# The SSM branch's output projection moved from the merge stage into the attention stages, in plain fp32

### What is the reference?

```python
def ssm_branch(u, h0_re, h0_im, lw):      # -> out = z * sigmoid(z @ w_glu + b_glu), states
    ...

def layer_back(h, outs, ng, so, mg, p_l, lw):
    o_c, o_s, o_w = outs
    o = ng[..., 0:1] * o_c + ng[..., 1:2] * o_s + ng[..., 2:3] * o_w
    a = o.reshape(b, t, ATT_WIDTH) @ lw['w_att_br']          # 512 x 1024
    s = so @ lw['w_ssm_br']                                  # 512 x 1024
    h = h + (mg[:, :, 0] * a + mg[:, :, 1] * s) @ lw['w_o']  # 1024 x 1024
    f = rmsnorm(h, lw['ffn_norm'])
    h = h + (silu(f @ lw['w_ffn_gate']) * (f @ lw['w_ffn_up'])) @ lw['w_ffn_down']
    g = sigmoid(rmsnorm(h, lw['ple_norm']) @ lw['w_ple_gate'])
    return h + g * (p_l @ lw['w_ple'])
```

### What does the change do?

The `ssm` groups leave the merge stage, and with them the split of `zsu` and half of each `att` weight slab. `branch(p)` makes half (272 columns) of one of the eight output blocks with four plain fp32 matmuls, into one PSUM bank (bank 7 for p < 10, bank 3 from then on); `branch_take(p)` multiplies it on VectorE with the gate into the gate's own place, so that there is one part at a time. Parts 0 to 9 stand on TensorE at the end of the prompt's steps 5 to 14, and their takes on VectorE at the end of steps 6 to 15; parts 10 to 15 stand at places in the sample's attention. The weights of the branch come by loads of their own, the gates in two interleaved sets, and the slabs of the merge stage are asked for in another order. Because bank 7 is taken, the turned probabilities alternate between banks 4 and 5. The sample's scores against the new tokens go to bank 7 - tile instead of bank 3, with the waits that this needs.

```diff
@@ -144,9 +144,7 @@
         for m in range(2):
             group(("glu", 2 * s + m), [(w, k * 256 + m * P, P, k) for k in range(4)])
     for c in range(KC):
-        w = slab("att", c)
-        group(("att", c), plain_steps(w, 4))
-        group(("ssm", c), [(w, 512 + k * P, P, k) for k in range(4)])
+        group(("att", c), plain_steps(slab("att", c), 4))
     for c in range(KC):
         group(("wo", c), plain_steps(slab("wo", c), KC))
     for m in range(KC):
...
@@ -351,7 +350,7 @@
         Psb = uT_flat[:, 0:8 * T].rearrange("p (m a b) -> p m a b", m=2, b=T)
         PTs = [ar(2048, 4, T), ar(11968, 4, T)]
         PTc = ar(14144, TILES, 2, P)
-        PT_BANKS = (4, 5, 7)
+        PT_BANKS = (4, 5)
         csum = ar(4748, 64)
         cs, ce = [ring[:, s, :].rearrange("p (a b) -> p a b", b=32) for s in (5, 6)]
 
...
@@ -376,6 +375,9 @@
         PS_ = ar(14656, 1056)
         Qb = ar(15712, DB, 32)
         bias_turned = ar(MG0, 8, P)
+        gate_of = [ar(MG0 + KC * TT * q, KC, TT) for q in range(2)]
+        ssm_w_at = [20736 + 512 * c for c in range(6)] + [19136, 20736 + 512 * 5]
+        ssm_w = [ar(o, 4, P) for o in ssm_w_at]
         open_blocks = small[:, 55:71]
 
         hT = ar(0, KC, TT)
...
@@ -558,6 +561,11 @@
 
         def out_of(name):
             return taken[pair_of[name]], use_of[name]
+
+        def branch_out(p):
+
+            c, h = p // 2, p % 2
+            return bank(7 if p < BESIDE_PROMPT else 3)[:, 0:HT], slice(h * HT, (h + 1) * HT), c
 
         def keys_turned(b):
 
...
@@ -759,11 +768,16 @@
                               bass.AP(bias_line.tensor, DT - 1, [[SHIFTS * LPITCH, HEADS], [LPITCH, DT], [1, PAST + DT]])).then_inc(S["biasS_in"], 16)
 
             eng.wait_ge(S["gate_moved"], 256)
-            def gates_back(q, n):
-                eng.dma_start(gate_mix[:, q:q + n, :], gate_spill[:, q * TT:(q + n) * TT].rearrange("p (a b) -> p a b", b=TT)).then_inc(S["gate_moved"], 16)
-
-            for q in range(2, 16, 7):
-                gates_back(q, 7)
+            def gates_back(odd, c, n, arrived):
+                src = gate_spill.rearrange("p (c q n) -> p q c n", q=2, n=TT)[:, odd, c:c + n, :]
+                eng.dma_start(gate_of[odd][:, c:c + n, :], src).then_inc(S[arrived], 16)
+
+            gates_back(1, 0, KC, "odd_gates_in")
+            for c in range(6):
+                load_branch(c)
+            eng.wait_ge(S["s_taken"], 64)
+            eng.wait_ge(*past("branch_w_in", 16 * 6))
+            load_branch(6)
             eng.wait_ge(S["tb_done"], 12)
             window("cache_k_win", kwin, 1, "kwin_in")
             eng.wait_ge(S["tb_done"], 24)
...
@@ -771,16 +785,23 @@
                 load_slab(n)
             eng.wait_ge(S["ss_done"], 2)
             window("cache_v_win", vwin[1], 1, "vwin_in")
+            eng.wait_ge(*past("branch_done", 12))
+            eng.wait_ge(*past("branch_w_in", 16 * 7))
+            load_branch(7)
             eng.wait_ge(S["sexp"], 4)
-            gates_back(0, 2)
+            gates_back(0, 0, 5, "even_gates_in")
             eng.wait_ge(S["so_done"], 1)
             load_slab(35)
+            load_slab(36)
+            eng.wait_ge(*past("branch_done", 16))
+            eng.wait_ge(*past("even_gates_in", 16))
+            gates_back(0, 5, 3, "even_gates_in")
             eng.wait_ge(S["so_done"], 2)
+            load_slab(37)
             eng.wait_ge(S["so_taken"], 4)
+            load_slab(38)
             eng.wait_ge(S["h_moved"], 16)
             eng.dma_start(arena[:, 0:KC * TT], h_spill).then_inc(S["h_moved"], 16)
-            for n in range(36, 38):
-                load_slab(n)
             def load_gate(c):
                 eng.dma_start(w_set[0 if c == 0 else 1 + (c - 1) % 2][:, 0:SLAB].rearrange("p (k n) -> p k n", k=KC),
                               gate_w[:, :, P * c:P * c + P]).then_inc(gate_in[c % 2], 16)
...
@@ -941,7 +962,7 @@
                 eng.wait_ge(S["pt_done"], t + 1)
                 if q == 0 and m >= 2:
                     eng.wait_ge(S["o_done"], m - 1)
-                eng.activation(PTs[m % 2][:, q, 0:W], bank(PT_BANKS[t % 3])[:, 0:W], ACT.Copy).then_inc(S["pt_copied"], 1)
+                eng.activation(PTs[m % 2][:, q, 0:W], bank(PT_BANKS[t % 2])[:, 0:W], ACT.Copy).then_inc(S["pt_copied"], 1)
 
 
         @block.scalar
...
@@ -1525,6 +1545,14 @@
                     x = Psb[:, m % 2, q, 0:P * (i + 1)]
                     eng.tensor_scalar(x, x, inv[:, q:q + 1], None, ALU.mult).then_inc(S["probs_ready"], 1)
 
+            def branch_take(p):
+
+                out, cols, c = branch_out(p)
+                if p == 0:
+                    eng.wait_ge(*past("odd_gates_in", 16))
+                eng.wait_ge(*past("branch_done", p + 1))
+                eng.tensor_tensor(gate_of[1][:, c, cols], gate_of[1][:, c, cols], out, ALU.mult).then_inc(S["branch_taken"], 1)
+
             def take_o(i):
                 eng.tensor_copy(oT[:, :, i * P:(i + 1) * P], bank(6).rearrange("p (a b) -> p a b", b=P)).then_inc(S["o_taken"], 1)
 
...
@@ -1820,6 +1848,8 @@
                 if g == 1 and m > 4:
                     eng.wait_ge(S["o_done"], 4 * (m // 4))
                     take_o(tile_of(m - 4))
+                if 5 < m <= 5 + BESIDE_PROMPT:
+                    branch_take(m - 6)
             norm_probs(15)
             eng.wait_ge(S["o_done"], 16)
             take_o(0)
...
@@ -1905,30 +1935,36 @@
                     dst = oT[r, :, T + 16 * tile:T + 16 * tile + 16].rearrange("p g (b t) -> p b g t", t=DT)
                     eng.tensor_copy(dst, src).then_inc(S["so_taken"], 1)
 
+            branch_take(10)
             sample_blocks(0)
             sample_choice(0)
             sample_blocks(1)
+            branch_take(11)
             sample_scores(0)
             sample_blocks_out(0)
             sample_sums(0)
             sample_choice(1)
+            branch_take(12)
             sample_scores(1)
+            branch_take(13)
             sample_blocks_out(1)
             sample_sums(1)
+            branch_take(14)
+            branch_take(15)
             sample_out(0)
             sample_out(1)
 
-            for k in range(KC):
+            for k in range(4):
                 eng.wait_ge(S["in_high"], k + 1)
                 tt(mixed_lo[k], mixed_in[k], f32(mixed_hi[k]), ALU.subtract).then_inc(S["in_split"], 1)
-            eng.wait_ge(S["gate_moved"], 304)
+            eng.wait_ge(*past("branch_taken", 16))
             for c in range(KC):
-                for q, nm in enumerate(("att", "ssm")):
-                    x = gate_mix[:, 2 * c + q, :]
-                    eng.wait_ge(*done((nm, c)))
-                    eng.tensor_tensor(halves(x), halves(x), both(pair_of[(nm, c)]), ALU.mult).then_inc(taken[pair_of[(nm, c)]], 1)
-                eng.wait_ge(*out_of(("ssm", c)))
-                tt(mT[:, c, :], gate_mix[:, 2 * c, :], gate_mix[:, 2 * c + 1, :], ALU.add).then_inc(S["mixed"], 1)
+                x = gate_of[0][:, c, :]
+                eng.wait_ge(*past("even_gates_in", 16 if c < 5 else 32))
+                eng.wait_ge(*done(("att", c)))
+                eng.tensor_tensor(halves(x), halves(x), both(pair_of[("att", c)]), ALU.mult).then_inc(taken[pair_of[("att", c)]], 1)
+                eng.wait_ge(*out_of(("att", c)))
+                tt(mT[:, c, :], x, gate_of[1][:, c, :], ALU.add).then_inc(S["mixed"], 1)
                 if c:
                     mix_low(c - 1)
             mix_low(KC - 1)
...
@@ -2508,10 +2543,10 @@
                 for q in range(4):
                     t = 4 * m + q
                     eng.wait_ge(S["probs_ready"], t + 1)
-                    if t >= 3:
-                        eng.wait_ge(S["pt_copied"], t - 2)
+                    if t >= 2:
+                        eng.wait_ge(S["pt_copied"], t - 1)
                     for c in range(tile_of(m) + 1):
-                        ins = eng.transpose(bank(PT_BANKS[t % 3])[:, c * P:(c + 1) * P], Psb[:, m % 2, q, c * P:(c + 1) * P], ident)
+                        ins = eng.transpose(bank(PT_BANKS[t % 2])[:, c * P:(c + 1) * P], Psb[:, m % 2, q, c * P:(c + 1) * P], ident)
                     ins.then_inc(S["pt_done"], 1)
 
             def values(m):
...
@@ -2533,6 +2568,22 @@
                     ins = eng.matmul(out[kv], vc_p[r, :], PTc[r, i, g // 2, :], start=False, stop=True)
                 ins.then_inc(S["o_done"], 1)
 
+            def branch(p):
+
+                out, cols, c = branch_out(p)
+                if p == 0:
+                    eng.wait_ge(S["glu_ready"], 4)
+                    eng.wait_ge(*past("branch_w_in", 16 * 6))
+                if p == BESIDE_PROMPT:
+                    eng.wait_ge(S["s_taken"], 64)
+                if c >= 6 and cols.start == 0:
+                    eng.wait_ge(*past("branch_w_in", 16 * (c + 1)))
+                if p:
+                    eng.wait_ge(*past("branch_taken", p))
+                for k in range(4):
```

(65 more changed lines are left out.)

1 line of the change is left out of this document (removed).

### What did one profiled run look like?

One profiled execution on the slowest core, in us unless ns is written; L12 is line 12 of the kernel. 1 busy time (PEld: TensorE's weight loads), 2 busy tenths in 40 slices (PEclk: granted clock), 3 DMA queues, 4 the chain that ended last, 5 costly groups with the idle time before them and its releaser, 6 DMA issues.

```text
span 1086.5 us, 20590 instructions
## 1 busy us (share of the span) xinstructions
PE 1041.3 (96%) x8381; PEld 988.0 (91%) x8381; DVE 644.7 (59%) x1322; ACT 479.0 (44%) x885; POOL 259.2 (24%) x131
## 2 busy tenths in 40 slices
PE   6999999999999999988999989999999989999997
PEld 5899999998999966665899989999999989999997
DVE  5896886104432236863486989989889841111643
ACT  5466322345232257865423465546555641222422
POOL 4442422332000000021444510000000154444350
PEclk9999999999999999999899999999999999999998
DMA  9543273866339005247534123333333432233302
GB/s 239 129 112 99 78 237 91 260 197 229 102 69 110 1 21 210 91 148 221 170 91 129 46 58 99 98 98 98 98 102 98 123 85 88 82 93 93 113 4 83
DMA packets 164585, 124.75 MB, mean 115 GB/s; under 512 B 21187, under 2 KB 153771, under 8 KB 162700
## 3 DMA queue, kind: packets, MB, share of 16 engines
q1 hardware_dynamic: 160828, 106.63, 35.7%
q0 software_dynamic: 3456, 16.78, 4.5%
q10 hardware_dynamic: 208, 0.03, 0.0%
HBM read 109.66 MB, written 15.69 MB: 115 GB/s over the span
## 4 chain that ended last, share of the span: by engine, by line
PE 83%; DVE 7%; ACT 4%; issue 2%; DMA 2%; SPq 2%; POOL 1%; ACTq 0%; DVEq 0%
PE pair L2174 12%; PE pair L2176 12%; PE pair L2175 12%; PE pair L2357 10%; PE pair L2359 10%; PE pair L2358 10%; PE pair L2181 3%; PE pair L2527 2%; DVE arena L1453 2%; PE pair L2504 1%; PE pair L2514 1%; PE pair L2352 1%; DMA ring<-in_w_in 1%; DVE arena_r L1453 1%; SPq L698 1%
## 5 line engine op out<-in xcount | busy, mean ns | idle before, releaser
L863 POOL TENSOR_TENSOR ring_r<-ring,ring_r 128x1024 fp32r<-128x1024 f32 (+2 forms) x79 | 196.3, 2489 | 533.7 <-ACT ring_r L979 511.1
L2174 PE MATMUL pair<-arena_r,ring_r 128*128 128x272 f32 (+1 forms) x976 | 286.5, 294 | 4.2 <-DVE zT_r L1453 2.1
L2176 PE MATMUL pair<-arena_r,ring_r 128*128 128x272 f32 (+1 forms) x976 | 284.1, 291 | 0.0
L2174 PEld LDWEIGHTS pair<-arena_r,ring_r 128*128 128x128 f32 (+1 forms) x976 | 184.2, 189 | 5.0 <-ACT zT L1032 2.3
L2176 PEld LDWEIGHTS pair<-arena_r,ring_r 128*128 128x128 f32 (+1 forms) x976 | 184.0, 189 | 0.4
L2175 PE MATMUL pair<-uT_r,ring_r 128*128 128x272 f32 (+1 forms) x592 | 170.3, 288 | 0.0
L2175 PE MATMUL pair<-arena_r,ring_r 128*128 128x272 f32 x480 | 139.0, 290 | 0.0
L979 ACT ACTIVATE ring_r<-ring 128x1024 fp32r<-128x1024 f32 (+2 forms) x79 | 80.6, 1023 | 98.2 <-PE pair L2176 76.3
L2175 PEld LDWEIGHTS pair<-uT_r,ring_r 128*128 128x128 f32 (+1 forms) x592 | 110.2, 186 | 0.6
L1453 DVE TENSOR_TENSOR arena<-arena 128x256 f32<-128x256 f32 (+6 forms) x150 | 97.6, 673 | 2.9 <-ACT arena L1320 0.3
L2357 PE MATMUL pair<-arena_r 128*128 128x256 f32 (+2 forms) x324 | 95.2, 294 | 0.6 <-ACT kcT_s L1316 0.6
(11 more groups left out here) (390 smaller groups left out, 2391.5 us busy)
## 6 DMA issues: line engine op xcount, KB each, us to landing
ring<-in_w_in SPq DMA_DIRECT2D x26, 512.0 KB, 4.2
ring<-in_w_ffn_gate SPq DMA_DIRECT2D x21, 512.0 KB, 3.8
ring<-in_w_ffn_up SPq DMA_DIRECT2D x21, 512.0 KB, 3.9
ring<-in_w_ffn_down SPq DMA_DIRECT2D x16, 512.0 KB, 4.2
gate_spill<-arena SPq DMA_DIRECT2D x16, 272.0 KB, 4.8
ring<-in_w_o SPq DMA_DIRECT2D x8, 512.0 KB, 3.9
ring<-in_w_ple_gate SPq DMA_DIRECT2D x8, 512.0 KB, 4.2
arena<-gate_spill SPq DMA_DIRECT2D x2, 1904.0 KB, 12.0
```

What stands on the lines that cost most here:

```text
L863: eng.tensor_tensor(ring_r[:, n % RING, 0:slab_size(n)], ring[:, n % RING, 0:slab_size(n)], hi, ALU.subtract).then_inc(S["slab_split"], 1)
L2174: eng.matmul(out, w_hi, x_hi(k)[:, cols], start=n == 0, stop=False)
L2176: ins = eng.matmul(out, w_lo, x_hi(k)[:, cols], start=False, stop=n == len(steps) - 1)
```

### How fast was the old version?

| what | value |
|---|---|
| median of 3 runs | 1088.57 us (1087.32 to 1089.1) |
| span of the profiled execution | 1086.5 us |
| TensorE matmul (PE) busy | 1041.3 us, 96% |
| TensorE weight load (PEld) busy | 988.0 us, 91% |
| VectorE (DVE) busy | 644.7 us, 59% |
| ScalarE (ACT) busy | 479.0 us, 44% |
| GpSimd (POOL) busy | 259.2 us, 24% |
| chain that ended last | PE 83%, DVE 7%, ACT 4%, issue 2%, DMA 2%, SPq 2%, POOL 1% |
| mean DMA rate | 115 GB/s |

### What did the forecast say?

TensorE was taken to set the pace, VectorE close behind. Merge -24, prompt +38, sample +5, banks and weights +2 gave +21 us: 1110 us, range 1099 to 1119 us.

### Did it help?

Slower: a run takes 3.4% more time than it did.

The changed kernel takes 1125.73 us (median of 4 runs, 1123.49 to 1127.77) against 1088.84 us for the one before: ratio 1.0336, 95% interval 1.0314 to 1.0358, so 36.9 us slower. The profiled execution has a span of 1121.7 us against 1086.5 us, a difference of 35.2 us.

A forecast was written before the change was run, and what follows sets the result against it.

The forecast's parts named there:

- main cause: Prompt's attention: VectorE takes each part only after that head's turning and values, so both engines run in turn; 38 us.
- the banks' term: Prompt's attention before the first part: two banks instead of three for turned probabilities add about 1 us.
- the sample's term: Sample's attention: six parts are 11 us of work; with 8.65 us of TensorE idle there, they cost 5 us.
- A step of 256 keys: Prompt's attention: a head of 256 keys takes 2.40 + 2.81 + 1.8 + 0.5 = 7.5 us instead of 3.45.
- the turns: Prompt's attention: the share of the 38 us beyond the ten parts' 18 us of matmuls, put at 20 us.
- a wait for weights: Before the prompt's parts: the branch's weights, queued behind the gates, perhaps add another 1 us.
- The merge stage gives back what was forecast: Merge stage: 192 SSM matmuls at 0.126 us go away, about 24 us less, and VectorE keeps up.
- The way to a faster result: Whole kernel: if VectorE's waits are hidden and only TensorE's work counts, -6 us, about 1083 us; faster had chance 0.06.

### Why was the prediction right in direction and too small?

I forecast 1110 us, 21 us slower, with a range up to 1119 us. It became 1125.73 us, 36.9 us slower than 1088.84 us. The main cause was named, and its mechanism held; what failed were sizes: the banks' term, the sample's term, and a clock that had no term at all.

**Main cause: TensorE and VectorE take turns in the prompt's attention.** VectorE's take of a part stands at the end of its list for a step, while TensorE makes that part only after the turning that VectorE has just released. So VectorE waits through turning, values and part (44.2 us over ten takes), and TensorE then waits for the next reductions. With the takes placed one step later and all the same work, the kernel took 1098.93 us instead of 1125.73 us, so this order is 26.8 us of the 36.9. With one matmul instead of four in each of the ten parts (a quarter of their sum) it still took 1110.51 us, and the prompt's stage, with the GLU, was 124.1 us against 91.1 us before. A step of 256 keys was forecast at 7.5 us instead of 3.45 us, and takes 7.9 us. I had put the whole at 38 us: 18 us of matmuls and 20 us for the turns. The stage took 134.3 us in the changed kernel's trace and 115.3 us with the later takes, which gives 19.0 us for the turns; of the other 24.2 us, 5.1 us are the banks' and 1 us a wait for weights, which leaves about 18 us for the matmuls. That step was right, as far as one trace each can say it: in a second trace of the changed kernel the stage took 140.0 us, at a lower clock.

**The merge stage gives back what was forecast.** I said 24 us for the 192 matmuls of the three-term form at 0.126 us; the stages from the merge on became 22.8 us shorter. VectorE all but kept up: while TensorE made these products it waited for VectorE once, for 1.9 us (587 to 634 us), and not at all in the same products before (63.00 of 63.00 us busy from 532 us on).

**Two banks instead of three: the term was mis-sized.** I allowed 1 us. In the kernel before, with two banks and nothing else changed, the time was 1094.18 us against 1088.22 us, 6.0 us more, and the turning waited for ScalarE's copies 9.1 us in 16 places instead of 3.1 us in 5. I took the banks to matter only in the steps ahead of the first part; the wait stands in the later steps as well.

**The sample's attention: the term was mis-sized.** I let 11 us of matmuls cost 5 us because waits for copies stood behind four of the six places. The stage grew by 9.1 us, 1.9 us of it because the eleventh part ran at the lower clock; with the later takes, where it did not, the stage grew by 7.3 us. What counts is how long TensorE itself was idle in these places: 1.57 us ahead of the first, then 0.69, 0.69 and twice about 0.2 us, 3.4 us in all, and 11 - 3.4 = 7.6 us. The four copies fill 3.6 us of the chain of waits (0.61 to 1.12 us each), but for half of that TensorE was still at work. With two of the six parts moved to places where TensorE had been idle for 1.79 and 2.10 us, the kernel with the later takes fell from 1098.93 to 1093.60 us.

**The clock was left out.** The sum had no term for it. At the end of the prompt the changed kernel's TensorE is idle 2.19 and 1.34 us between bursts, and the granted clock falls to 0.91 in the window from 510 to 520 us and to 0.66 from 520 to 531 us. Two parts there, the tenth and the eleventh, last 3.78 and 4.00 us instead of 2.10 us, 3.6 us together (the second is the 1.9 us of the sample). With the later takes these idle times are gone, and both parts last 2.10 us. The lower clock also fell on code that the change doesn't touch: from 44 to 48 us the granted clock was 0.62 and from 371 to 379 us 0.57 in the changed kernel's profile, 1.00 in both before, and the GLU started 5.7 us late. In a second profile of the same kernel the GLU was only 1.0 us late, but the prompt took 5.7 us more, at 0.83 of the clock in three windows of 10 us that stood at 1.00 in the first, and at 0.79 instead of 0.91 in a fourth. The Trainium skill, "TensorE: Matmul & The Clock Gate", section "What's actually happening", says that the same kernel shows a different number of slow matmuls from run to run. The two traces of the changed kernel agree in so far as low stretches came in one and not in the other; but at the start of the merge stage both have the same 12 slow matmuls. Why the changed kernel's mean granted clock is 0.973 to 0.982 in its ten runs, against 0.980 to 0.987 before, was not separated from its idle time by a run. It fits that with the later takes it is 0.981 to 0.988. In the nine traces the GLU started at 387.0 to 388.0 us in four and at 392.0 to 393.8 us in five, and the changed kernel has one of each; how much of this is in the medians is left open.

The result is 16 us above the forecast. Without the turns the forecast's sum is -24 + 18 + 5 + 2 = +1 us, and with the later takes the kernel was 10.7 us slower than before (1098.93 against 1088.22 us): 5 us for the banks, 2 us for the sample, 1 us less from the merge, and some 2 us that are not accounted for. The other 6 to 7 us went with the order of the takes: 26.8 us by the medians, where I had priced the turns at 20 us and the traces show 19.0 us in the prompt. That they are the lower clock, which comes with this order, fits the granted clocks but is argued, not shown.

**The way to a faster result did not come.** I had named 1083 us for the case that only TensorE's work counts, with 13 us for the 18 us of the ten parts. With the takes later, which is that case, it is 1098.93 us: beside the prompt TensorE has little idle time (it was busy 9.43 and 9.31 of 10 us from 450 to 470 us in the kernel before), so a part costs nearly its whole 1.8 us, and plain fp32 needs 29 us (64 matmuls at 0.458 us) for what the three-term form does in 24 us. In these runs the move paid only for parts that lie in idle time. Four such parts, with three banks kept, took 1082.19 us, 5.8 us under the kernel before.

### What carries over to other kernels?

When work is put into a stage where two engines hand results to each other, place its consumer at least one step behind the point where the producer reaches it, or the two lose their overlap: that order alone, with the clock that came with it, cost 26.8 us here. Count a filler as free only for the time in which its engine itself has nothing to do (read it from that engine's own timeline, not from the length of the wait on the chain), and look for such a gap just ahead of a dense stretch, where filling it kept the clock up in both kernels that did so. A buffer lent to new work is part of its price: the third bank was worth 6.0 us.

### What did the runs show of the hardware?

- After 2.10 us of idle time TensorE's next 27 matmuls of 272 columns came 0.23 us apart, at the level of 1.2 GHz; with a part of 2.0 us filling that gap they came 0.126 us apart at once. The number of slow ones differs between kernels: behind the same gap, of 2.11 us, it was 12 in both traces of the changed kernel, worth 1.2 us instead of 2.7 us.
- The granted clock fell to 0.57 from 371 to 379 us although TensorE was recorded busy throughout (8.00 of 8.00 us), in some executions and not in others, for the same instructions. In the changed kernel's trace TensorE was at 64 small matmuls of 31 columns when it fell (368.12 to 372.19 us), with no idle time; the kernel before has the same matmuls there, and its clock stayed at 1.00. The kernel with four parts in idle places had it too in its profile (0.58) and was still the fastest.
- A plain fp32 matmul of 272 columns takes 0.458 us at the full clock (two records, each 0.229 us behind the last), 3.6 times the 0.126 us of one matmul of the three-term form, so three terms (0.378 us) are cheaper than one plain matmul.
